# One ring slot filled at the end of the projections, one row buffer outside the ring, router spread

### Which function is being tuned?

```python
def reference(x, ...):
    h = rmsnorm(x, attn_norm_g)
    proj = h @ w_in                                   # q, k, v of both groups, forget logits
    y_a = rmsnorm(forgetting_attention(q_a, k_a, v_a, log_f), fox_out_g)
    y_b = rmsnorm(stick_breaking_attention(q_b, k_b, v_b), sb_out_g)
    x = x + concatenate([y_a, y_b], axis=-1) @ w_out
    h2 = rmsnorm(x, ffn_norm_g)
    x = x + moe_ffn(h2, ...)
    return rmsnorm(x, final_norm_g)

def moe_ffn(h, ...):
    logits = h @ w_router + b_router
    top_vals, top_idx = lax.top_k(logits, 4)
    gates = softmax(top_vals)
    # each expert, for the rows routed to it:
    #   gu = xb @ w_gate_up[e] + b_gate_up[e]; act = clamped SwiGLU(gu)
    #   y  = act @ w_down[e] + b_down[e]; y * gate is added to the token's row
```

### What was edited?

The normalized rows h2 of a tile go through one buffer of 1024 columns in `big` in place of slot 7 of the ring, so each tile's square waits until the previous tile's rows are stored. The rows of xres go to acc_rows tile by tile behind each h2 store, on the same queue, in place of all four after the gather. Slot 7 comes third in the order of the ring and is filled at the end of the projections; the other loads move up by one. The two halves of a tile's output projection get a transpose between them and the router behind them, one tile earlier than before, and the sum of squares of the second group moves between the first two. VectorE makes the routing of tiles 0 and 1 before it reads the last half tile, and that of tiles 2 and 3 one by one.

```diff
-ORDER = [0, 1, 4, 5, 2, 3, 6, 7, 8]
+ORDER = [0, 1, 7, 4, 5, 2, 3, 6, 8]
...
-        h2 = part(ring[:, 7, :], NT, D)
+        h2 = big[:, 9216:10240]
...
             load(0)
             sp.wait_ge(proj_done, 24)
             load(1)
+            load(2)
             sp.wait_ge(score_done, NU)
...
             sp.wait_ge(y_ready, NPAIR)
...
-            load(2)
             load(3)
+            load(4)
             sp.wait_ge(op_done, 2 * NT)
-            load(4)
+            load(5)
             sp.wait_ge(op_done, 4 * NT)
-            load(5)
             load(6)
-            sp.wait_ge(gathered, 16)
-            sp.wait_ge(h2_out, 16 * NT)
             load(7)
             sp.wait_ge(acc_out, 16 * NT)
             sp.wait_ge(h2t_done, 2 * NT)
             sp.wait_ge(h2_ready, NT)
+            sp.wait_ge(gathered, 16)
             load(8)
...
             for t in range(NT):
                 act.wait_ge(x1_ready, 2 * NT + 2 * (t + 1))
-                nc.scalar.activation(h2[:, t, :], xres[:, t, :], ACT.Square,
+                if t > 0:
+                    act.wait_ge(h2_out, 16 * t)
+                nc.scalar.activation(h2, xres[:, t, :], ACT.Square,
                                      accum_out=ssq[:, 12 + t:13 + t]).then_inc(ss1, 1)
                 root(12 + t, 1)
                 act.wait_ge(h2_ready, t + 1)
-                act.dma_start(h2_rows[t * P:(t + 1) * P, :], h2[:, t, :]).then_inc(h2_out, 16)
+                act.dma_start(h2_rows[t * P:(t + 1) * P, :], h2).then_inc(h2_out, 16)
+                act.dma_start(acc_rows[t * P:(t + 1) * P, :], xres[:, t, :]).then_inc(acc_out, 16)
...
             act.wait_ge(gathered, 16)
-            for t in range(NT):
-                act.dma_start(acc_rows[t * P:(t + 1) * P, :], xres[:, t, :]).then_inc(acc_out, 16)
...
             for t in range(NT):
                 read_op(8 + 2 * t)
-                read_op(9 + 2 * t)
                 if t >= 1:
                     read_h2t(t - 1)
+                if t == 3:
+                    route((0, 1))
+                read_op(9 + 2 * t)
                 norm_1(t)
             read_h2t(NT - 1)
-            route((0, 1))
-            route((2, 3))
+            route((2,))
+            route((3,))
...
             for t in range(NT):
                 project_out(8 + 2 * t)
-                project_out(9 + 2 * t)
                 if t == 0:
                     sum_squares(1)
                 if t > 0:
                     transpose_h2(t - 1)
-                if t > 1:
-                    router(t - 2)
+                project_out(9 + 2 * t)
+                if t > 0:
+                    router(t - 1)
             transpose_h2(NT - 1)
-            router(NT - 2)
             router(NT - 1)
```

More of the change, by code:

```diff
@@ L918, in norm_1 @@
                 rms(12 + t, 1, D)
-                nc.vector.tensor_scalar(h2[:, t, :], xres[:, t, :], rstd[:, 12 + t:13 + t], None, ALU.mult
+                nc.vector.tensor_scalar(h2, xres[:, t, :], rstd[:, 12 + t:13 + t], None, ALU.mult
                                         ).then_inc(h2_ready, 1)
```

### What did one profiled run look like?

The page is one execution under the profiler, slowest core; times in us unless marked ns, Lnnn a source line. Parts: engine busy times, 40 slices in busy tenths (PEclk is TensorE's granted clock), DMA queues, the critical chain, the costliest instruction groups (busy, mean ns, idle before and its releaser), DMA issues.

```text
span 1456.0 us, 18298 instructions
## 1 busy us (share of the span) xinstructions
PE 1311.8 (90%) x6926; PEld 520.2 (36%) x6926; DVE 454.3 (31%) x1213; ACT 263.7 (18%) x602; POOL 136.6 (9%) x184
## 2 busy tenths in 40 slices
PE   3999998999699999999989899997898988997893
PEld 1435544555233333333323233332232322332231
DVE  2014445454533223223323233231132322321232
ACT  2024444341011101101101011010010100110012
POOL 1000000017000100010000001010000010110000
PEclk9999999999799999999999999998999999998897
DMA  9112111015799999999999999999999999999973
GB/s 319 58 58 117 58 58 59 1 46 239 303 356 405 406 409 371 399 389 408 402 400 404 399 397 392 409 397 400 405 397 396 404 407 376 386 400 398 411 303 123
DMA packets 57560, 453.69 MB, mean 312 GB/s; under 512 B 10120, under 2 KB 10120, under 8 KB 24432
## 3 DMA queue, kind: packets, MB, share of 16 engines
q1 hardware_dynamic: 44576, 424.82, 72.0%
q0 software_dynamic: 6320, 17.31, 4.9%
q10 hardware_dynamic: 6528, 9.65, 1.8%
HBM read 438.24 MB, written 17.84 MB: 313 GB/s over the span
## 4 chain that ended last, share of the span: by engine, by line
PE 71%; DMA 23%; DVE 2%; ACT 2%; issue 1%; ACTq 1%; POOLq 0%; DVEq 0%
PE bank L1404 24%; DMA ring<-in_w_gate_up_dram 21%; PE bank L1451 10%; PE bank L1428 8%; PE bank L1206 8%; PE bank L1288 4%; PE bank L1203 4%; PE bank L1466 4%; PE bank L1364 2%; PE bank L1226 1%; PE bank L1263 1%; PE bank L1245 1%; PE bank L1394 1%; PE bank L1434 1%; DMA h_rows<-ring 1%
## 5 line engine op out<-in xcount | busy, mean ns | idle before, releaser
L1404 PE MATMUL bank<-ring,big 128*64 128x512 f32 x2048 | 491.9, 624 | 61.8 <-DMA ring<-in_w_gate_up_dram 60.0
L1404 PEld LDWEIGHTS bank<-ring,big 128*64 128x64 f32 x2048 | 147.5, 141 | 341.7 <-issue 248.8
L1451 PE MATMUL bank<-ring,big 128*64 128x512 f32 x1024 | 236.0, 597 | 2.8 <-issue 2.7
L1069 DVE TENSOR_SCALAR big<-bank 128x256 f32<-128x256 f32 x64 | 27.2, 424 | 376.9 <-PE bank L1404 376.9
L1451 PEld LDWEIGHTS bank<-ring,big 128*64 128x64 f32 x1024 | 69.6, 136 | 133.0 <-issue 126.3
L1428 PE MATMUL bank<-ring,big 128*32 128x512 f32 x1024 | 115.3, 603 | 0.0
L1206 PE MATMUL bank<-ring 128*128 128x512 f32 x256 | 111.4, 592 | 0.9 <-issue 0.9
L702 ACT ACTIVATE big<-big 128x256 f32<-128x256 f32 x64 | 26.7, 417 | 369.9 <-DVE big L1069 369.9
L447 POOL TENSOR_TENSOR pausing<-onesrow 1x1 f32<-1x1 f32 x65 | 12.7, 195 | 852.1 <-PE bank L1364 570.5
L1105 DVE TENSOR_SCALAR big<-bank,gate 64x512 f32<-64x512 f32 x32 | 24.1, 753 | 192.2 <-PE bank L1451 192.2
L710 ACT COPY big<-bank 128x256 f32<-128x256 f32 x64 | 24.2, 377 | 282.5 <-PE bank L1434 282.5
(11 more groups left out here) (185 smaller groups left out, 1062.0 us busy)
## 6 DMA issues: line engine op xcount, KB each, us to landing
ring<-in_w_gate_up_dram SPq DMA_DIRECT2D x128, 2048.0 KB, 26.3
ring<-in_w_down_dram SPq DMA_DIRECT2D x64, 2048.0 KB, 24.7
ring<-in_w_in_dram SPq DMA_DIRECT2D x6, 2048.0 KB, 17.1
ring<-in_w_out_dram SPq DMA_DIRECT2D x2, 2048.0 KB, 8.3
h_rows<-ring ACTq DMA_DIRECT2D x5, 512.0 KB, 5.7
ring<-in_x_dram SPq DMA_DIRECT2D x4, 512.0 KB, 5.9
ring<-negc_rows ACTq DMA_DIRECT2D x1, 2048.0 KB, 6.6
acc_rows<-ring ACTq DMA_DIRECT2D x4, 512.0 KB, 10.6
```

The costliest lines, as they stand in the source:

```text
L1404: last = nc.tensor.matmul(sc_bank[p][h * PAIR:(h + 1) * PAIR, :], x[:, k, 0:PAIR], w[:, k % 2, q * 512:(q + 1) * 512], start=False, stop=( ...
L1451: last = nc.tensor.matmul(down_bank[half * PAIR:(half + 1) * PAIR, :], actT[:, q // 2, jj, (q % 2) * PAIR:(q % 2 + 1) * PAIR], w[:, q % 2, ...
```

### How long did it take before?

| | before |
|---|---|
| median of 3 runs | 1457.38 us (1454.91 to 1457.39) |
| profiled execution | 1457.73 us, span 1456.0 us, granted clock 0.955 |
| PE busy | 1311.8 us (90%) |
| DVE, ACT, POOL busy | 454.3, 263.7, 136.6 us |
| moved by DMA | 453.69 MB, 312 GB/s over the span |
| chain that ended last | PE 71%, DMA 23% (ring<-in_w_gate_up_dram 21%) |
| idle of PE before L1404 (gate/up of the experts) | 61.8 us, of which 60.0 for DMA ring<-in_w_gate_up_dram |

### Faster or slower?

About level: a run takes 0.38% more time than it did.

| | before | after |
|---|---|---|
| median of 6 runs each | 1457.57 us (1454.91 to 1458.28) | 1463.52 us (1458.29 to 1465.27) |
| profiled execution, its span | 1457.73 us, 1456.0 us | 1465.27 us, 1463.5 us |
| ratio after to before | | 1.0038, 95% interval 1.0020 to 1.0055 |
| tenth load issued (first slot given back) | 402.90 us | 410.65 us (366.85 + 43.80) |
| matmuls of the first expert (L1404) start | 383.63 us | 391.50 us |

What follows compares the result with a forecast made beforehand. The expert-weight stream was taken to bound the kernel from 405 us, so the end moves with the first expert's start. Store about 1.4 us later, gather about 1 us saved: +0.4 us, predicted 1457.8 us, range 1453.5 to 1461.

Steps and rivals of the forecast that it cites:

- The step that failed: Between last projections and first expert: reordered work summed by durations, last tile's row store leaving about 1.4 us later.
- The sum without the wait: Path to the first expert: store about 1.4 us later, gather about 1 us shorter, total +0.4 us.
- a routing pass of VectorE, 2.85 us: Before the last row store: a router pass of 2.85 us put ahead of the last tile's norm.
- Moving the sum of squares: Between two projections, before the last row store: moving it there gives back about 1.7 us.
- the index of the gather: Before the first expert's gather: index stays where it was, one pass moved forward and one split in two.
- the early slot: Expert weight ring before the tenth load: filling one slot earlier moves 2 MB into idle DMA time, counted 0 us.
- the strongest way to the slow side: Norms waiting for previous row stores, accumulator stores in the same queue: two waits of 2 to 3 us, about 1462 us.
- A small term that missed: First expert's gather: with no 2 MB load beside it any more, it saves about 1 us.

### Why was the prediction wrong?

**The main cause.** The prediction gave 1457.8 us, no change; the kernel took 1463.5 us instead of 1457.6. The output projection of a tile runs in two halves of eight matmuls (a projection half), and the router has one group of 16 small matmuls for each tile. The change puts the first router group on TensorE between two projection halves, before the router's weights have landed. In the profiled run TensorE waits 2.15 us for them, its granted clock then falls from 1.00 to 0.50 (from 2.4 to 1.2 GHz), and the router group and the projection half behind it take 2.58 and 6.43 us instead of 1.87 and 3.68. The changed kernel with nothing altered but an early load of these weights took 1457.75 us (ratio to before 0.9998, interval 0.9990 to 1.0007), and the kernel before with nothing but the changed order of TensorE and VectorE took 1463.92 us (ratio 1.0044, 1.0031 to 1.0058). Together they show the cause: the new order makes the loss, and it does so because the weights land too late for it.

**The step that failed.** The prediction summed the work in its new order by durations and put the last tile's row store about 1.4 us later. It gave nothing for a wait: it never asked whether each moved instruction finds its inputs at its new place. The router's weights were issued in the kernel before at 333.8 us and landed 10.1 us later, at 343.9 us, 7 us before its first router group (350.8 us). In the new order that group is due at 341.8 us. In the trace after, the store left 7.5 us later than before.

**The sum without the wait.** With the weights out of the way the store left at 365.6 us against 363.3 before, 2.3 us later: the sum was about 1 us short even without the wait. It had counted a routing pass of VectorE, 2.85 us, as standing in front of the last tile's norm. That pass ran beside TensorE's last projection half and held back the reading of that half by 0.6 us (362.07 against a projection that ended at 361.45 us). What the sum left small was on TensorE: one router group (1.7 us) and one transpose (0.9 us) more stand ahead of the last projection half, and one group waited 0.2 us for its tile. Moving the sum of squares gave back 1.7 us, as forecast. The projections began 0.7 us later in this run, for a cause that stays open. Together that is 2.4 us. It doesn't show in the median (1457.75 us against 1457.69); by the tenth load of expert weights, the first that needs a slot given back, 1.6 us were left (404.47 against 402.90 us).

**The index moved too.** The prediction left the index of the gather, which names the rows of the first expert, where it was, as one routing pass moved forward and one was split in two. With the weights loaded early it was ready at 375.9 us against 373.1 before, 2.8 us later; in the changed kernel at 380.8 us. The last tile's router group waited 2.48 us for its transposed rows and then took 3.62 us, at a granted clock of 0.50 (366.8 to 370.4 us), where the last two groups together took 3.66 us before. It cost nothing only because the row store landed still later, by 0.6 us with the weights early and by 1.2 us in the changed kernel. With a 2 MB load held back in addition to the early weights, the store took 5.4 us instead of 11.1, and the gather started just 0.6 us earlier, as it then waited for the index.

**What the wait costs.** It is more than the wait itself. Between the changed kernel and the one with the weights early the router group starts 2.26 us later (344.02 against 341.76), but the transpose two steps on starts 5.70 us later (352.68 against 346.98): the other 3.4 us are the router group and the projection half at half clock. Little of it is made up later: the gather starts 5.43 us later, and the medians differ by 5.8 us. The fall of the clock isn't certain in each run: in one run with the changed order alone the clock stayed at 1.00 behind a wait of 2.09 us, and that run took 1457.62 us, where the others took 1462.6 to 1465.1. With the wait partly filled by two extra matmuls the profiled run kept full clock, and the median was 1461.18 us (ratio 1.0027, 1.0014 to 1.0040). So it is shown that the wait brings the loss, and that in the profiled run most of it is clock; what share it is on average stays open. The Trainium skill, "TensorE: Matmul & The Clock Gate", section "HAM oscillation — how this bites in real kernels", describes waits for DMA of about 3 to 5 us between groups of matmuls that send TensorE back to its lower clock. The trace after agrees as to the fall (0.50 behind the wait), though its wait was shorter, 2.15 us; the one run at 1.00 shows that it needn't happen.

**Why issuing earlier didn't help.** The sum of squares was moved between two projection halves, so the load of the router's weights was issued 2.8 us earlier, at 331.0 us. It landed at 343.9 us all the same: 12.9 us for 128 KB, while 6 MB of expert weights were moving. Issued near the start of the kernel it took 5.5 us. The load waits for the end of the attention, since its buffer lies over space that the attention uses. In the kernel before, the last of the three large loads, issued at 325.7 us, took 18.0 us and landed at 343.7 us, and the small one at 343.9. The Trainium skill, "DMA: Bandwidth & Descriptors", section "Queues, rings and completion order", says that each DMA engine takes turns between the queues that have work, packet by packet. The trace agrees so far as the small load wasn't shut out and landed with the large ones; no run here tells turns from another way of sharing.

**What held: the early slot is worth nothing.** The prediction counted 0 us for a slot filled earlier, because the stream of weights can only run at full rate from the moment the first expert gives back a slot. The runs bear this out. With the early slot, the single buffer and the stores of xres to acc_rows all in place but the old order of the engines, the kernel took 1457.11 us (ratio 0.9997, 0.9988 to 1.0007), and with the router's weights early, holding a 2 MB load back until the gather had landed gave 1456.92 us instead of 1457.75. If the fill had saved its transfer, about 5 us would have shown. DMA was 6% busy from 390 to 405 us with everything filled early. From the tenth load to the end the profiles of all seven kernels need 1050.1 to 1053.1 us.

**What held in part: the strongest way to the slow side.** The prediction named the single buffer and the stores in one queue as what could make it slow. The wait exists: ScalarE waited 8.5 us for the first row store in the trace after. But it ran beside TensorE's own work. With the router's weights early it left 0.22 us of idle time on TensorE in front of the second router group, and with the old order of the engines no loss in time that can be measured (1457.11 us). That the time given for it, 1462 us, came near the measured one is luck: the loss had another cause.

**A small term that missed.** The gather was to save 1 us, as no 2 MB load is issued beside it any more. It took 4.35 us in the changed kernel instead of 4.22. There was nothing to save: the kernel before issued that load when the gather had landed, at 379.6 us, and during the gather DMA was 0.28 busy before and 0.27 after (the two columns behind the clock are DMA share and GB/s; before first):

```profile
375.40:379.60 4.20, 0.27 (x4) 0.18 (x4) 2.97 (x15) 0.00 (x0) 1.09 (x1) 0.50 0.28 82
```

```profile
383.10:387.50 4.40, 0.27 (x4) 0.18 (x4) 3.01 (x15) 0.00 (x0) 1.13 (x1) 0.50 0.27 78
```

### What carries over to other kernels?

When work moves to an earlier place in an engine's order, take each input it reads and look up when that input lands in the old trace, the small loads above all: an input on which nothing waited in the old order can have little slack. Here it was 7 us, and the new order moved the reader forward by 9. A wait on TensorE may be priced with two values, its length alone and its length plus the matmuls behind it at half clock: a gap of 2 us in a full stretch cost nearly 6 us in the one trace where the clock fell. And filling a slot early gained nothing here, as all slots were full before the first one came free again; where a slot would still be filling at that moment, the answer can be another, which no run here tried.

### What did the runs show of the hardware that was not expected?

- Waits of 2.15 and 2.09 us for the same load, in the same place of TensorE's order, were followed once by a granted clock of 0.50 for about 7 us and once by 1.00 throughout. The kernels whose first router group waits for its weights spread over 7 to 8 us (1458.3 to 1465.3, 1457.6 to 1465.1, 1457.6 to 1465.8). Those without the wait spread over 3.3, 3.9 and 5.8 us in twelve runs each, and the kernel before over 5.7 us in 29 runs (1454.7 to 1460.5). That the clock makes the difference is not shown.
- 128 KB took 5.5 us near the start of the kernel and 10.1, 12.9, 12.8 and 13.9 us behind the 6 MB, issued 333.8, 331.0, 329.9 and 331.0 us into the span; the landing stayed at 342.7 to 344.9 us.
- The last store of 512 KB of rows took 11.1 us from issue to landing with 4 MB of loads issued shortly before it, and 5.4 us with 2 MB.
